# Second norm and router logits from sums taken during the output projection, a later residual, and expert weights fetched in pairs

## The chip, the cores and the metric

The kernel runs on one core of one Trainium2 chip. The metric is the device time of one execution in microseconds (us). Engines are named as in the profile: PE (TensorE matmul), PEld (its weight load), DVE (VectorE), ACT (ScalarE), POOL (GpSimd) and SP (SyncE, which here only issues DMAs).

## The reference, cut to what matters

One decoder layer for 264 tokens (256 of a prompt, 8 decode samples) with 1024 channels. A token mixer (gated DeltaNet beside a Conformer convolution) ends in an output projection; the second half is a top-4-of-32 mixture of experts:

```python
    m, ... = token_mixers(h, ...)              # ends in: return merged @ w_out, ...
    x = x + gt1 * rmsnorm(m, p['g_post_mix'][l])
    h = rmsnorm(x, p['g_pre_ffn'][l]) * (1.0 + sc2) + sh2
    f = moe(h...)                              # logits = h @ w_router + b_router; top 4; softmax; experts
    x = x + gt2 * rmsnorm(f, p['g_post_ffn'][l])
```

Each expert has a gate-up matrix of 1024x2048 and a down matrix of 1024x1024, in float32: 12 MB per expert, 403 MB for the 32. The kernel reads all of them once.

## The kernel before

Five instruction streams, one per engine, are written out by hand and meet through semaphores; there is no planner. Activations of the first half are channel-major: 8 tiles (`KD = 8`) of 128 channels by 264 tokens.

**Output projection (L603 to L610, L1208 to L1212).** PE makes the eight output tiles ("out", 0) to ("out", 7), each of 8 matmuls with 264 columns, into two PSUM banks in turn. ACT takes each: its square into `gcvT`, its value times the gain `cg[:, 1]` into `kT`. PE sums each square over channels with a matmul against ones (`square_sum`, L785 to L790).

**Residual, second norm, logits (L1694 to L1722, L1260 to L1267, L2050 to L2062).** When all eight tiles are there, ACT takes the root of the sum, DVE its reciprocal over 264 columns, and DVE scales `kT` and adds it to x in `qT`, tile by tile (`x1_ready`). ACT squares each new tile, PE sums the squares again (`square_sum(1, k)`), ACT and DVE make the second norm's factor. POOL multiplies the sum by the gain into `hT` and then by the factor (two instructions of 128x1056). PE makes the logits in four column strips of the array (L807), DVE scales them and PE turns them token-major.

**Rows for the gather.** ACT adds the shift to `hT` (L1272); PE transposes it to token-major (24 matmuls, L824); ACT copies the 264 rows and writes them to a DRAM scratch, `h2rows` (L1279 to L1281).

**Selection and tables.** DVE finds the top 4 (L1724 to L1745), PE ranks tokens within each expert (L830, L833), DVE turns ranks into one-hot masks (`one_hot`, L1771), PE multiplies them with token numbers and gates (L848), DVE writes the table of row numbers and gates (L1792 to L1795), and POOL gathers the token rows of two expert blocks with one indirect DMA into `Xg` (`gather`, L2069).

**Experts.** Blocks of 64 token slots are run one after another, one expert after another (33 blocks; one of the experts has two blocks, done at once by `both`, L954 and L974). PE transposes the gathered rows (`rows_in`, L875), ACT copies them to `XT` (`rows_up`, L1285), PE runs gate-up (L880) and down (L888). An expert's weights are six parts of 2 MB. There are eight slots for parts (four in the old `ring`, two in `spare`, two in `work`). Part number `at = 6 e + i` goes into slot `at % 8`, and SP issues its load when part `at - 8` has been used (`part_used`, L461 for experts of fixed place, L465 for placed ones). Within SP everything is in order: before the first load that reuses a slot it waits for `rows_out[1]` and loads the down biases (L482, L483).

**End.** The last blocks are placed into `yacc`, the third norm is made, and four DMAs write y.

**What sets the order around the change.** Each engine's own program order. SP issues, while the output projection runs, the router weights `wr`, the constants `cx`, the bias table `btab`, and then the parts that fill the free slots.

Of the kernel before, what the change touches and what calls it, by code (L numbers as in the profile page):

```python
# [28 lines left out]
P = 128  # L29
D = 1024  # L30
# [55 lines left out]
for _name, _n in (("iota", NT), ("strict_upper", P), ("tokid", 3), ("valid", 3), ("experts", E), ("blocks", OVF)):  # L86
# [22 lines left out]
         + [2, 0, 1, 2, 3, 0, 1, 2, 3, 0, 1, 2])  # L109
# [36 lines left out]
def build(nc, A, O):  # L146

    ctx = ExitStack()
    with ctx:
# [16 lines left out]

        phase1 = ExitStack()
# [87 lines left out]
        strip_logits = G[:, 0, 0:NT]  # L255
# [13 lines left out]
        def cxc(name):  # L269
# [14 lines left out]
        slot = [ring_slot[:, 3, :], ring_slot[:, 0, :], spare[:, 0, :], spare[:, 1, :],  # L284
                work_slot[:, 0, :], work_slot[:, 1, :], ring_slot[:, 1, :], ring_slot[:, 2, :]]
        rowbuf = [yw[:, 0, :], yw[:, 1, :], G[:, :, :].rearrange("p a n -> p (a n)")]
# [36 lines left out]
        drow_copy = sem("drow_copy"); dm_ready = sem("dm_ready")  # L323
        ln_centred = sem("ln_centred"); ln_power = sem("ln_power")
        ln_norm = sem("ln_norm"); conf_ready = sem("conf_ready")
        og_sq = sem("og_sq"); og_root = sem("og_root")
# [3 lines left out]
        h2_ready = sem("h2_ready"); cg_ready = sem("cg_ready"); router_in = sem("router_in"); h2_part = sem("h2_part")  # L330
        SAMPLES_IN, SHIFT_IN, ROOT_IN, STRIPS_IN = 1, 2, 3, 4
        SHIFT_DONE, STRIPS_DONE, LOGITS_DONE = 1, 2, 3
        in_moe = sem("in_moe")

        weights_in = [ring_in[3], ring_in[0], sem("spare_in0"), sem("spare_in1"),
                      sem("work_in0"), sem("work_in1"), ring_in[1], ring_in[2]]
        before = [16 * PLACE.count({0: 3, 1: 0, 6: 1, 7: 2}[i]) if i in (0, 1, 6, 7) else 0 for i in range(SLOTS)]
# [3 lines left out]
        hot_ready = sem("hot_ready"); tab_ready = sem("tab_ready"); novf_ready = sem("novf_ready")  # L341
# [35 lines left out]
        for at, kinds in ((-1, (("table", 0),)), (0, (("table", 1), ("gates", 0))),  # L377
                          (2, [("bias", m) for m in range(4)]), (3, [("bias", m) for m in range(4, KD)])):
            SIDE[at] = list(kinds)
# [20 lines left out]
        def turns(at):  # L400

            return at // SLOTS + 1
# [16 lines left out]
        def _(sp):  # L419
# [39 lines left out]
            def load(e, i):  # L459
                at = position(e, i) % SLOTS  # L460
                sp.dma_start(slot[at], A["experts"][e, i, :, :]).then_inc(weights_in[at], 16)  # L461

            def load_placed(owner, e, i):
                at = position(e, i) % SLOTS
                sp.dma_start(slot[at], A["experts"][bass.ds(owner, 1), i, :, :].rearrange("e p n -> p (e n)")  # L465
# [16 lines left out]
            sp.wait_ge(rows_out[1], 16)  # L482
# [1722 lines left out]
```

## Time and profile before

| | us |
|---|---|
| median of 3 runs | 1523.86 (1523.71 to 1526.58) |
| the profiled execution | 1533.19 |
| its span | 1531.4 |

| engine | busy us | share of the span |
|---|---|---|
| PE | 1392.8 | 91% |
| DVE | 598.4 | 39% |
| ACT | 282.5 | 18% |
| POOL | 68.7 | 4% |

The DMA queues moved 493.59 MB, 322 GB/s over the span. The page gives, beside the busy time of engines, a row of 40 slices of the span (38.3 us each) with the share of the 16 DMA engines that was busy; a row of the chain of waits that ended last; and groups of instructions by line. The profiled execution is 9.3 us longer than the median of the runs without a profile, so differences are worked out inside it and then taken from the median.

### The profile page before, as it was taken

Reading aid. Unit: us, or ns where it says so; the run is one execution under the profiler, and the core shown is the slowest. Engines: PE = TensorE matmul, PEld = TensorE weight load, DVE = VectorE, ACT = ScalarE, POOL = GpSimd, SP = SyncE. Lnnn points to the kernel's source line nnn. Section 1 sums busy time; section 2 is a strip of 40 time slices with the busy share of each in tenths; the row PEclk is TensorE's granted clock in tenths of the full one; section 3 lists DMA queues with packets and bytes.
Section 4 is the critical chain, followed back from the end, with each engine's and each line's share of the span. In section 5 each row is a group of like instructions: output and inputs, shape, how many; then the busy total and the mean of one; then the engine's idle time right before and its main releaser. Section 6 shows DMA issues by size and latency. Waiting matters only on the chain.

```text
span 1531.4 us, 17587 instructions
## 1 busy us (share of the span) xinstructions
PE 1392.8 (91%) x6697; PEld 751.2 (49%) x6697; DVE 598.4 (39%) x1552; ACT 282.5 (18%) x593; POOL 68.7 (4%) x65
## 2 busy tenths in 40 slices
PE   6999999999999959999989986999998888888886
PEld 3888898876777733334333332334333332233232
DVE  2556976968643243335333221212221211221123
ACT  2434311112340221111111110111111111111011
POOL 0000002204000020000000000000000000000000
PEclk8999999998999979999999998999999999999996
DMA  9634243142763919999999999999999999999990
GB/s 391 259 110 165 110 151 111 56 152 85 290 244 110 387 47 411 426 427 428 426 428 427 427 426 427 428 426 426 429 424 429 426 428 427 427 428 425 428 389 31
DMA packets 40147, 493.59 MB, mean 322 GB/s; under 512 B 6968, under 2 KB 7736, under 8 KB 10624
## 3 DMA queue, kind: packets, MB, share of 16 engines
q1 hardware_dynamic: 35760, 485.48, 76.1%
q0 software_dynamic: 2528, 4.33, 0.8%
q10 hardware_dynamic: 1776, 2.65, 0.5%
q8 instruction: 55, 0.90, 0.2%
q14 instruction: 28, 0.23, 0.0%
HBM read 488.83 MB, written 8.45 MB: 325 GB/s over the span
## 4 chain that ended last, share of the span: by engine, by line
PE 62%; DMA 29%; issue 4%; DVE 3%; ACT 1%; POOL 0%; SPq 0%; DVEq 0%; POOLq 0%; ACTq 0%
PE ps L880 15%; DMA ring<-experts_dram 14%; PE ps L535 12%; PE ps L888 9%; DMA spare<-experts_dram 7%; DMA work<-experts_dram 7%; PE ps L607 6%; PE ps L865 3%; PE ps L954 2%; PE ps L730 2%; DMA ring<-mix_dram 1%; PE ps L744 1%; PE ps L566 1%; PE ps L894 1%; PE ps L747 1%
## 5 line engine op out<-in xcount | busy, mean ns | idle before, releaser
L880 PE MATMUL ps<-ring,XT 128*64 128x512 f32 x992 | 232.4, 613 | 41.8 <-DMA ring<-experts_dram 25.6
L1925 DVE TENSOR_TENSOR hT<-ps,btab 128x256 f32<-128x256 f32 (+1 forms) x64 | 27.7, 433 | 471.1 <-PE ps L894 471.0
L535 PE MATMUL ps<-hT,ring 128*128 128x264 f32 x768 | 191.9, 398 | 1.6 <-DVE hT L1396 1.6
L880 PEld LDWEIGHTS ps<-ring,XT 128*64 128x64 f32 x992 | 69.9, 140 | 190.5 <-issue 146.6
L535 PEld LDWEIGHTS ps<-hT,ring 128*128 128x128 f32 x768 | 142.8, 193 | 24.1 <-issue 2.2
L880 PE MATMUL ps<-work,XT 128*64 128x512 f32 x512 | 116.5, 597 | 15.8 <-DMA work<-experts_dram 15.8
L1803 DVE TENSOR_TENSOR yacc<-yacc,ps 128x264 f32<-128x264 f32 x136 | 58.3, 429 | 175.0 <-PE ps L865 173.8
L880 PE MATMUL ps<-spare,XT 128*64 128x512 f32 x480 | 109.5, 597 | 17.5 <-DMA spare<-experts_dram 17.5
L888 PE MATMUL ps<-ring,AT 128*64 128x512 f32 x512 | 116.9, 598 | 0.0
L1469 DVE SCALAR_TENSOR_TENSOR cvT<-uP,pv,cvT 128x256 f32<-128x256 f32 x240 | 103.9, 500 | 0.0
L865 PE MATMUL ps<-row,yw 128*128 128x264 f32 (+1 forms) x272 | 85.4, 429 | 6.7 <-DVE slot_gate L1795 3.1
L880 PEld LDWEIGHTS ps<-work,XT 128*64 128x64 f32 x512 | 35.2, 137 | 90.0 <-issue 66.8
L880 PEld LDWEIGHTS ps<-spare,XT 128*64 128x64 f32 x480 | 32.9, 136 | 87.9 <-issue 59.5
L865 PEld LDWEIGHTS ps<-row,yw 128*128 128x128 f32 (+1 forms) x272 | 45.7, 194 | 59.6 <-issue 39.2
L1290 ACT ACTIVATE yw<-ps 64x512 f32<-64x512 f32 x62 | 36.7, 592 | 156.1 <-PE ps L888 155.7
L888 PEld LDWEIGHTS ps<-ring,AT 128*64 128x64 f32 x512 | 33.9, 136 | 61.6 <-issue 60.9
L1300 ACT ACTIVATE G<-ps 128x512 f32<-128x512 f32 x31 | 18.5, 597 | 236.1 <-PE ps L880 236.1
L607 PE MATMUL ps<-hT,ring 128*128 128x264 f32 x256 | 61.4, 396 | 0.0
L888 PE MATMUL ps<-spare,AT 128*64 128x512 f32 x256 | 58.5, 598 | 0.0
L607 PEld LDWEIGHTS ps<-hT,ring 128*128 128x128 f32 x256 | 48.9, 195 | 12.6 <-issue 4.5
L1294 ACT ACTIVATE hT<-hT 128x256 f32<-128x256 f32 x62 | 25.8, 417 | 156.5 <-DVE hT L1928 156.5
L2069 POOL DMA_INDIRECT Xg<-h2rows_dram,slot_row x17 | 17.1, 1004 | 781.2 <-DVE yacc L1803 649.1
(413 smaller groups left out, 1569.6 us busy)
## 6 DMA issues: line engine op xcount, KB each, us to landing
ring<-experts_dram SPq DMA_DIRECT2D x96, 2048.0 KB, 34.0
spare<-experts_dram SPq DMA_DIRECT2D x48, 2048.0 KB, 33.5
work<-experts_dram SPq DMA_DIRECT2D x48, 2048.0 KB, 34.6
ring<-mix_dram SPq DMA_DIRECT2D x32, 2048.0 KB, 8.8
ring<-sdn_dram SPq DMA_DIRECT2D x2, 2048.0 KB, 8.0
s_sample_dram<-ring SPq DMA_DIRECT2D x2, 2048.0 KB, 6.5
hT<-xT_dram SPq DMA_DIRECT2D x1, 1056.0 KB, 9.8
qT<-xT_dram SPq DMA_DIRECT2D x1, 1056.0 KB, 6.5
```

Source lines behind the costliest of these rows:

```text
L535: mm = pe.matmul(ps[:, n % 2, 0:NT], ring[:, PLACE[j], k, (n % CPB) * P:(n % CPB + 1) * P], hT[:, k, :], start=(k == 0), stop=(k == KD - 1))
L607: mm = pe.matmul(out[:, 0:NT], ring[:, PLACE[j], k, (x % CPB) * P:(x % CPB + 1) * P], {"pw": cvT, "out": vT}.get(kind, hT)[:, k, :], start ...
L730: mm = pe.matmul(half(2 + g)[:, h % 4, :], (bB0 if l == 0 else bA)[:, h, :], ident if l == 0 else bMT[:, h, :], start=True, stop=True)
L865: mm = pe.matmul(out[:, 0:NT], yw[0:CAP * rows, p % 2, m * P:(m + 1) * P], place[0:CAP * rows, p % 2, :], start=True, stop=True)
L880: mm = pe.matmul(ps[CAP * h:CAP * (h + 1), j, :], x, w[:, h * UW + (k % 4) * 512:h * UW + (k % 4 + 1) * 512], start=(k == 0), stop=(k == K ...
L888: mm = pe.matmul(ps[CAP * h:CAP * (h + 1), 4, :], AT[:, k, :], w[:, a * D + h * 512:a * D + (h + 1) * 512], start=(k == 0), stop=(k == KD ...
L954: mm = pe.matmul(ps[:, banks[j][h], :], XT[:, p % 2, k, :], w[:, h * UW + (k % 4) * 512:h * UW + (k % 4 + 1) * 512], start=(k == 0), stop= ...
L1290: ins = act.activation(yw[CAP * r:CAP * (r + 1), p, h * 512:(h + 1) * 512], ps[CAP * h:CAP * (h + 1), 4, :], ACT.Copy)
L1294: return act.activation(nl[:, 3, 4 * j:4 * j + 4, :], nl[:, 0, 4 * j:4 * j + 4, :], ACT.Sigmoid, scale=ALPHA)
L1469: ins = dve.scalar_tensor_tensor(out=out, in0=src, scalar=wd[:, k, j:j + 1], in1=out, op0=ALU.mult, op1=ALU.add)
L1803: ins = dve.tensor_tensor(y, y, out[:, 0:NT], ALU.add)
L1925: dve.tensor_tensor(glu, turned_in[0], bias(0), ALU.add).then_inc(chain, 1)
```

## The change

1. **Sums during the projection.** After each output tile, DVE multiplies it with x (`cross`) and adds into an accumulator; ACT squares the raw tile and the scaled tile, DVE adds both into accumulators (264 columns each). With the sum of x squared (kept as `x_sums` from the first norm) the second norm's sum is (sum of x squared) + 2 r (sum of x m) + r squared (sum of m squared), where m is the scaled tile and r the first factor, per token. The sums over channels are made by matmuls of one column.
2. **Logits in two parts.** Router weights times the gain are made by POOL (`wr2`); the product with x is made after ("out", 3), that with m after the projection. DVE combines them per token.
3. **Token-major rows without `hT`.** x is loaded again as token rows (`xrows`, 1 MB, a new DMA ahead of the spare parts), multiplied by the gain row (two matmuls of 512 columns, `gain_rows`) on DVE after tile 3; m becomes token-major by matmuls with a diagonal matrix of the gain; DVE adds the two. The shift is no longer in the rows: ACT adds it in `rows_up`, which becomes 4 instructions of 128x128 in place of one of 128x512.
4. **Residual later.** `kT` times factor and the sum into `qT` move behind the first table, `one_hot(1)` and `bias_plus_one`. SP waits for all of it (`x1_ready`) before it goes on to the expert loads, and ACT before the first block.
5. **First table split.** A job "first" makes only the row numbers; the gates follow in a job of their own.
6. **Paired transfers.** Parts 12 to 185 are loaded two at a time (`load_two`, 4 MB, 32 KB in a row per partition on both sides); each waits until both slots are used. The first 12 and the last 6 parts stay single. Slots are renumbered, so the last mixing weights go to other ring places.

```diff
-         + [2, 0, 1, 2, 3, 0, 1, 2, 3, 0, 1, 2])
+         + [2, 0, 1, 2, 3, 0, 1, 2, 0, 1, 2, 3])
...
+        singles = lambda at: at < 2 * PARTS or at >= PARTS * (E - 1)
...
+            def load_two(e, i):
+                at = position(e, i) % SLOTS
+                sp.dma_start(slot_pair[at // 2], A["experts"][e, i // 2, :, :, :]).then_inc(weights_in[at], 16)
...
             sp.dma_start(btab[:, :], A["btab"]).then_inc(in_moe, 16)
+            sp.dma_start(hrow, A["xrows"]).then_inc(in_moe, 16)
...
-            sp.wait_ge(rows_out[1], 16)
+            sp.wait_ge(x1_ready, KD)
             sp.dma_start(bdn, A["bdn"]).then_inc(in_moe, 16)
...
                     at = position(e, i)
-                    if at < SLOTS:
+                    if at < SLOTS or (not singles(at) and i % 2 == 1):
                         continue
-                    sp.wait_ge(part_used, at - SLOTS + 1)
+                    last = at if singles(at) else at + 1
+                    sp.wait_ge(part_used, last - SLOTS + 1)
...
+            def gain_rows():
+                pe.wait_ge(router_pool, PREPARED)
+                for h in range(2):
+                    mm = pe.matmul(ps[:, 6 + h, :], ones[:, :], diag[:, 4 * h:4 * h + 4, :]..., start=True, stop=True)
...
             for k in range(KD):
                 fill(("out", k))
-                if k > 0:
-                    square_sum(0, k - 1)
+                if k == 2:
+                    gain_rows()
+                if k == 4:
+                    shift_products()
+                    pe.wait_ge(in_x2, 16)
+                    logit_strip_sums(3, qT, xs8)
+                if k == 6:
+                    pe.wait_ge(router_act, X_COPIED)
+                    pe.wait_ge(router_dve, SHIFT_IN)
+                    to_tokens(TOK_X, x_strips)
+                    shift_tokens()
+            token_sums(1, square_acc, square_part).then_inc(m_ss, 1)
+            logit_strip_sums(4, kT, ms8)
+            token_sums(2, cross_acc).then_inc(m_ss, 1)
+            token_sums(3, scaled_acc).then_inc(m_ss, 1)
+            to_tokens(TOK_M, m_strips).then_inc(rl_done, 1)
+            token_major(0)
+            ...
+            token_major(1)
...
+            dve.wait_ge(in_moe, 4 * 16)
+            for k in range(KD):
+                if 0 < k < KD - 1:
+                    dve.tensor_tensor(square_acc, square_acc, square_part, ALU.add).then_inc(sum_added, 1)
+                dve.wait_ge(*taken(unit))
+                dve.tensor_tensor(kT[:, k, NPR:NT], kT[:, k, NPR:NT], cg[:, 1, k, 1:], ALU.mult).then_inc(samples_scaled, 1)
+                cross = dve.tensor_tensor(cross_part if k > 0 else cross_acc, qT[:, k, :], kT[:, k, :], ALU.mult)
+                ...
+                    dve.tensor_tensor(cross_acc, cross_acc, cross_part, ALU.add).then_inc(sum_added, 1)
+                    dve.tensor_tensor(scaled_acc, scaled_acc, scaled_part, ALU.add).then_inc(sum_added, 1)
+                if k == 3:
+                    dve.tensor_tensor(hrow[:, 0, :], hrow[:, 0, :], wide(6), ALU.mult)
+                    dve.tensor_tensor(hrow[:, 1, :], hrow[:, 1, :], wide(6), ALU.mult).then_inc(dve_chain, 1)
...
             one_hot(0)
-            take(-1)
-            dve.memset(s3[0:1, 1, 0:1], 0.0).then_inc(tab_ready, 1)
+            gate_values()
+            take_job(("table", 0))
             one_hot(1)
             bias_plus_one()
+            dve.wait_ge(rl_done, R_BC)
+            for k in range(KD + 1):
+                if k < KD:
+                    dve.tensor_tensor(kT[:, k, :], kT[:, k, :], ps[:, 3, 0:NT], ALU.mult).then_inc(dve_chain, 1)
+                if k > 0:
+                    dve.tensor_tensor(qT[:, k - 1, :], qT[:, k - 1, :], kT[:, k - 1, :], ALU.add).then_inc(x1_ready, 1)
...
-                act.activation(XT[:, p % 2, 4 * q:4 * q + 4, :], ps[:, 7, :].rearrange("p (k n) -> p k n", k=4), ACT.Copy
-                               ).then_inc(xt_ready, 1)
+                for k in range(4 * q, 4 * q + 4):
+                    ins = act.activation(XT[:, p % 2, k, :], ps[:, 7, (k % 4) * P:(k % 4 + 1) * P], ACT.Identity,
+                                         bias=shift_col[:, k:k + 1])
```

## Rows read from the trace of the kernel before

**Rows 1.** The page's 40 slices: busy tenths of the DMA engines, and GB/s.
```profile
DMA  9634243142763919999999999999999999999990
GB/s 391 259 110 165 110 151 111 56 152 85 290 244 110 387 47 411 426 427 428 426 428 427 427 426 427 428 426 426 429 424 429 426 428 427 427 428 425 428 389 31
```

**Rows 2.** Stretches: us, busy by engine, PE clock, DMA share, GB/s.
```profile
573.00:600.00 27.00, 27.00 (x131) 9.79 (x129) 7.65 (x33) 4.50 (x7) 0.00 (x0) 1.00 0.93 385
600.00:650.00 50.00, 49.84 (x232) 18.95 (x230) 18.80 (x58) 7.62 (x14) 0.99 (x1) 1.00 1.01 426
1490.00:1500.00 10.00, 9.85 (x46) 4.33 (x46) 5.77 (x15) 2.14 (x4) 0.00 (x0) 1.00 0.12 49
```

**Rows 3.** SP's issues in time: start, length of the merged run, line, transfer, count.
```profile
574.15 3.76 SPq L461 DMA_DIRECT2D ring<-experts_dram  x2
```

**Rows 4.** Chain that ended last, 520 to 570 us: start, length, what.
```profile
525.92 0.45 PE ps L788 x2
532.30 7.00 PE ps L788 x14
541.78 2.42 POOL hT L2060
549.17 4.26 PE ps L824 x24
561.01 3.58 DMA Xg<-h2rows_dram,slot_row
568.38 10.88 PE ps L880 x40
```

**Rows 5.** PE in time: start, length, line, shape, records.
```profile
522.20 3.72 PE L607 MATMUL ps<-vT,ring 128*128 128x264 f32 x16
539.22 1.10 PE L807 MATMUL ps<-hT,wr 128*32 128x264 f32 x16
1022.86 14.00 PE L954 MATMUL ps<-ring,XT 128*128 128x512 f32 x32
1476.17 3.65 PE L880 MATMUL ps<-spare,XT 128*64 128x512 f32 x16 [1.15 <-DMA spare<-experts_dram]
```

**Rows 6.** DVE in time.
```profile
535.38 0.84 DVE L1705 TENSOR_TENSOR qT<-qT,kT 128x264 f32<-128x264 f32 x1
545.02 1.65 DVE L1725 TENSOR_TENSOR r<-r,top 128x96 f32<-128x96 f32 x1
549.53 0.26 DVE L1745 TENSOR_TENSOR r<-r 128x96 f32<-128x96 f32 x1
556.60 1.09 DVE L1771 TENSOR_TENSOR hot<-cx,rk 128x256 fp32r<-128x256 f32 x3
```

**Rows 7.** ACT in time.
```profile
526.60 0.18 ACT L1211 ACTIVATE kT<-ps 128x8 f32<-128x8 f32 x1
551.17 1.02 ACT L1279 ACTIVATE yw<-ps 128x1024 f32<-128x1024 f32 x1 [2.06 <-PE ps L824]
565.87 0.60 ACT L1285 ACTIVATE XT<-ps 128x512 f32<-128x512 f32 x1 [10.81 <-PE ps L875]
```

**Rows 8.** DMA packets and main queue's share, 515 to 524, then 1527 to 1530.5 us.
```profile
DMA packets 266, 3.83 MB, mean 426 GB/s; under 512 B 32, under 2 KB 32, under 8 KB 32
q1 hardware_dynamic: 265, 3.82, 99.9%
DMA packets 567, 1.08 MB, mean 308 GB/s; under 512 B 56, under 2 KB 56, under 8 KB 567
q1 hardware_dynamic: 567, 1.08, 81.1%
```

**Rows 9.** Issue to landing (us): 496 to 530, 574 to 620, 1070 to 1090.
```profile
btab<-btab_dram SPq DMA_DIRECT2D x1, 256.0 KB, 7.4
spare<-experts_dram SPq DMA_DIRECT2D x3, 2048.0 KB, 12.5
work<-experts_dram SPq DMA_DIRECT2D x1, 2048.0 KB, 16.6
```

More of the change, by code:

```diff
@@ L376, in build @@
         SIDE = {at: [] for at in range(-1, END + 1)}
-        for at, kinds in ((-1, (("table", 0),)), (0, (("table", 1), ("gates", 0))),
+        for at, kinds in ((-1, (("first", 0), ("table", 0))), (0, (("table", 1), ("gates", 0))),
                           (2, [("bias", m) for m in range(4)]), (3, [("bias", m) for m in range(4, KD)])):
@@ L659, in _ @@
             columns(3)
+            pe.wait_ge(m_root, 2)
+            for t, (t0, m) in enumerate(TILES):
+                mm = pe.matmul(sums(0)[0:m, t:t + 1], sq[0:1, 0, t0:t0 + m], ones[0:1, 0:1], start=True, stop=True)
+            mm.then_inc(m_ss, 1)
             for n in range(C_QK, C_U):
@@ new lines, in to_tokens, with shift_tokens @@
+            def to_tokens(at, strips_copy):
+                for t, (t0, m) in enumerate(TILES):
+                    mm = pe.matmul(ps[0:m, 5, at + E * t:at + E * (t + 1)], strips_copy[:, t0:t0 + m], strip_sum,
+                                   start=True, stop=True)
+                return mm
+            def shift_tokens():
+                pe.wait_ge(router_dve, SHIFT_IN)
+                for t, (t0, m) in enumerate(TILES):
+                    out = ps[0:m, 5, TOK_SHIFT + E * t:TOK_SHIFT + E * (t + 1)]
+                    if t < 2:
+                        pe.matmul(out, ones[0:1, :], shift_logits[0:1, :], start=True, stop=True)
+                    else:
+                        pe.matmul(out, ident[0:1 + NDE, 1:1 + NDE], shift_logits, start=True, stop=True)
@@ L791, in _, with token_sums @@
+            def token_sums(i, *parts):
+                for t, (t0, m) in enumerate(TILES):
+                    for src in parts:
+                        mm = pe.matmul(sums(i)[0:m, t:t + 1], src[:, t0:t0 + m], ones[:, 0:1],
+                                       start=(src is parts[0]), stop=(src is parts[-1]))
+                return mm
             for k in range(KD):
                 fill(("out", k))
-                if k > 0:
-                    square_sum(0, k - 1)
-            square_sum(0, KD - 1)
@@ new lines, in token_major @@
+            def token_major(t):
+                for k in range(KD):
+                    mm = pe.matmul(ps[:, (6, 3)[t] + k // 4, (k % 4) * P:(k % 4 + 1) * P], kT[:, k, t * P:(t + 1) * P], diag[:, k, :],
+                                   start=True, stop=True)
+                mm.then_inc(tm_done, 1)
+            pe.wait_ge(router_dve, SS_IN)
+            token_major(0)
+            pe.wait_ge(router_pool, COEF_IN)
+            pe.matmul(ps[:, 2, 352:352 + 2 * NDE], ones[0:NDE, :], coef8.rearrange("p i b -> p (i b)"),
+                      start=True, stop=True).then_inc(rl_done, 1)
@@ L843, in side @@
                     out = ps[:, side_bank(i), :]
-                    if kind == "table":
+                    if kind == "first":
+                        pe.wait_ge(hot_ready, 1)
+                        for pair in range(GRP // 2):
+                            for t, (t0, m) in enumerate(TILES):
+                                mm = pe.matmul(out[:, 2 * pair:2 * pair + 2],
+                                               hot[0:m, 0, t, 2 * pair:2 * pair + 2, :].rearrange("p e n -> p (e n)"),
+                                               tg[0:m, t, 2 * pair:2 * pair + 2, 0], start=(t == 0), stop=(t == 2))
+                    elif kind == "table":
                         pe.wait_ge(hot_ready, x + 1)
+                        if x == 0:
+                            pe.wait_ge(gate_ready, 2)
                         for pair in range(GRP // 2):
@@ L901, in weights @@
                 at = position(e, i)
[L902 removed]
+                pe.wait_ge(*arrival(at))
                 return slot[at % SLOTS]
@@ L1007, in _ @@
             side(-1)
+            pe.wait_ge(router_pool, RDIAG_IN)
+            for t, (t0, m) in enumerate(TILES):
+                mm = pe.matmul(ps[:, 3, t0:t0 + m], ones[0:m, :], rdiag[0:m, t0:t0 + m], start=True, stop=True)
+            mm.then_inc(rl_done, 1)
             rows_in(0, 0)
```

371 lines of the change are left out of this document (240 added, 131 removed).

## The prediction

> **What bounds the kernel now.** The first thing to read is the page's row of slices. From the sixteenth slice on the DMA engines are full and move 426 to 428 GB/s, until the last slice but one [rows 1]. Before that they are mostly half idle, with a dip to 47 GB/s in the fifteenth slice (536 to 574 us). So the expert half is bound by the stream of weights, although PE is busy beside it: in a 50 us stretch PE and DMA are both full [rows 2], and near the end PE waits 1.15 us for a part before it works 3.65 us on it [rows 5]. The second view is SP's queue. Eight slots hold the first eight parts; the ninth is issued at 574.15 [rows 3], and the stream ends some 1.2 us after 1490 (12% of ten us) [rows 2]. 184 parts of 2.097 MB at 427 GB/s need 904 us, and 574.15 + 904 = 1478; the gathered token rows (264 x 4 of 4 KB, 4.3 MB, 10 us) bring it to 1488, against the 1491 seen. The stream has no hole once it runs. What ends the kernel is therefore when the ninth load is issued, how fast the stream runs, and a tail of 40 us behind it. The third view, the chain of waits, shows what holds the ninth load: the serial stretch from the end of the last output tile (525.9) to the first expert matmul (568.38), and then 5.8 us until PE has used up part 0 [rows 3, 4]. A microsecond taken from it comes back whole at the end; work that moves under the stream is free. So there are two terms: the start of the stream, and its rate.
>
> **Part 1, the output projection gets longer.** A tile takes 3.56 us of PE (8 matmuls of 264 columns; the row's 3.72 with the last one's tail), a square sum 0.45 [rows 4, 5]. Seven square sums between tiles go: -3.1. New on PE: two gain matmuls of 512 columns; a 512-column matmul takes 14.00/16 = 0.87 [rows 5], two records to a matmul, so 1.75. Eight shift products, 0.64 by their place in the old chain (I take it as at most the 1.1 of the strip matmuls). The strips against x are the old 1.10 [rows 5] plus eight 8-column ones, 0.5. Six small turns, 1.7 at the old ones' 0.28 each. Together 5.7, net +2.6. Two stalls come with them. (a) DVE's loop starts only when `wr`, `cx`, `btab` and the new 1 MB of token rows are there: `btab`, issued at 496.8, landed 7.4 later, at 504.2 [rows 9], and 1 MB more at 427 GB/s is 2.5, so 506.7. POOL's product for the router weights waits for that too and takes 0.7, and PE waits for POOL at the gain rows: the third tile ends at 505.4, POOL is done at 507.4 to 507.6, a stall of 2.2. (b) The shift products wait for DVE's two multiplications of 128x1024 from PSUM: ACT takes 1.02 for one such read [rows 7], I take 1.15 for DVE, and they come behind the three sums of tile 3 (1.3) and its scaling (0.2), some 5 us after the tile; PE reaches the wait 3.5 after it: a stall of 1.6, with the bounds 0 and 3. In the other tiles DVE needs 0.35 to 0.43 for each of four 264-column operations and ACT 1.4 to 1.5, about 2 us beside 3.56 of PE, so neither holds PE. The last tile then ends at 525.8 + 2.6 + 2.2 + 1.6 = 532.2 to 532.7; I take 532.7, 6.9 later than before. Bounds 3 and 11.
>
> **Part 2, the chain behind it gets shorter.** Time from the end of the last tile, L. Gone are the second run of square sums (7.00), two reciprocals of 264 columns, the wait for the residual (its tiles cost 1.1 each), and POOL's two products (2.42 each) [rows 4, 6]. In their place: ACT's last square at L+0.5; six one-column sums at 0.2 to L+1.9; strips against m to L+3.5; six more sums to L+4.7 (DVE's three additions for the last tile end at L+2.8 and don't hold them); three turns to L+5.6; four tiny DVE steps of 0.2 and ACT's root beside them; logits ready at L+7.1. Before, they were ready at 544.3, which is L+18.5. That is 11.4 less. The selection took 5.2; one operation of it took 1.65 where its twin takes 0.26 [rows 6], in the time in which POOL's second product still ran (544.2 to 546.6). POOL now has only small pieces there, so I count 4.1: selection at L+11.2. DVE then adds the two token-row tiles, 2.3, while PE ranks, 2.1 (POOL's eight sample steps and PE's transposes end at L+7.5 to L+8 and hold nothing). Ranks to one-hot 2.25 (1.09 of it the masks [rows 6]): L+15.8. The row-number job: PE 1.2, DVE 0.35, POOL's start 0.9: the gather at L+18.3, and 3.58 for it [rows 4]: L+21.9. Rows were written 3 us earlier, and the gates' five steps lie under the gather. Before, this point was L+38.8. Two turns of the gathered rows (1.1 each) and two copies: the copy was 0.60 [rows 7] and is now four of 128x128. The row for 128x8 is 0.18, that for 128x512 0.60, so each of the four lies between, and overlapped they take some 1.1: +0.45 twice. First expert matmul at L+26.6 instead of L+42.6.
>
> Sum: 16.0 shorter from L, L later by 6.9, so 9.1 earlier: experts at 559.3, part 0 used at 565.1 instead of 574.15. Bounds 4 and 13.
>
> **Part 3, the residual behind the first table.** DVE: gates and table to L+20.4, masks 1.1, bias 0.3, then eight pairs at 1.1 [rows 6] plus 0.4: L+31.0. SP can't issue the ninth load before that; part 0 is used at L+32.4. So the residual is hidden by 1.4 us. If DVE is later than that, the stream starts later by as much, one for one. Queued behind SP's wait are the bias load and every further part; behind ACT's wait is the first copy of gate values, due 4 us later. The new ring places cost nothing: the last mixing weights are issued one step later, at 433 to 450, and the first use of the projection's is at 494.6.
>
> **Part 4, pairs.** 174 of the 192 parts go in 87 pairs, 87 x 9.8 = 855 us of stream. Does a longer row move faster? Two rows bound a packet's fixed time. In the weight stretch, 9 us x 16 engines x 0.999 over 266 - 33 large packets is 0.617 us for 16,384 B; in the output stretch 3.5 x 16 x 0.811 over 511 packets is 0.089 us for 2,112 B [rows 8]. A line through them has 37 ps per byte and 10.7 ns per packet. Rows of the mixing weights, in the kernel 2 KB pieces that follow each other, already go as packets of 16 KB, so I expect 32 KB packets here. Half the packets then save 87 x 8 x 10.7 ns = 7.4 us (8 rows per engine and pair). Bounds: 0 if packets stay at 16 KB, 10 at the upper end for the reading error of the two rows, and 2 of loss, since nothing shows such a packet. I take 7.4.
>
> The Trainium skill bears on this ("DMA: Bandwidth & Descriptors", Where 436 GB/s comes from): the port fabric gives 435.2 GB/s at most. The trace's 427 is 98.1% of that; by the rule 855 us could lose at most 16, so 7.4 is inside. The same page (Why small descriptors are slow) has about 3 cycles of fixed cost per packet; as an estimate by that page, on the 512 beats of a 16 KB packet this is 0.6%, and halving it would save 2.5 us instead of 7.4.
>
> A pair has a price at the end: its first half can be used only when both have landed. Of the last paired expert the down pair lands when its second part did, and PE has two parts (7.3) and the small work between them (1.8) to do at once, where it had done one early. I follow PE with 3.65 a part from there: part 3 of the last expert ends 1.0 later than before. +1.0, bounds 0 and 3. SP's wait for two free slots costs nothing as long as a load's second part is issued over 2 x 4.9 + 2 = 11.8 before it lands: the shortest such times are 12.5 early in the stream and 16.6 behind the double expert [rows 9].
>
> **Sum.** 9.1 + 7.4 - 1.0 = 15.5. The profiled execution's 1533.2 becomes 1517.7; the median of the runs without a profile is 9.3 lower, 1523.9, and becomes 1508.4.
>
> **Rivals.**
> *Packets don't get cheaper.* For it: no row shows a packet above 16 KB, and the stream is at one rate from start to end, whatever else runs. Against: the fit above. Then 9.1 - 1.0 = 8.1, 1516.
> *The start moves little.* The projection is delayed at more points (DVE's loop has the late start, PE has four new waits), or the residual ends after part 0. For it: the margin of 1.4 in part 3, and two stalls that I could only estimate. Against: every one of them has slack of a tile. With the upper bound for L (11 instead of 6.9) and 2 us for SP's wait 3.0 is left; with the pairs 9.4 is gained: 1514.5.
> *Pairs starve the stream (slower).* Early in the stream and behind the double expert a load is issued only 12.5 to 16.6 before it lands [rows 9]. If PE is slower per part than I think, or the pair lands in one piece later, each pair is issued a part (3.65 to 7.0 for the double expert [rows 5]) too late, and the engines idle. It decides from an issue-to-landing time of 11.8 downwards. Ten pairs before 700 us at 3.65 less the margin of 0.7, and six behind the double expert at 7.0 less its 4.8, are 30 + 13 = 43 us: 1551 at the worst, and at half of that 1530. For it: the early margin is 0.7. Against: the early parts to number 11 stay single, the margin grows by 0.6 with every part, and in the steady stretch it is 17 us.
>
> **How the numbers follow.** Forecast 50%, packets no cheaper 27%, little from the start 14%, starved 9%. The forecast's own bounds (start 4 to 13, pairs 0 to 10) give 1501 to 1519. The range takes in the first two rivals and leaves out the starved case and half of the tails: 1501 to 1520. A measurement of this kernel can tell about 0.2%, 3 us. Faster than 1520.8: the first three cases but for a few per cent, 0.85; within 3 us 0.06; slower 0.09.
>
> **What would show it.** Last output tile's end at 529 to 537. Logits of all tokens about 7 us behind it, the first gather about 18, the first expert matmul about 27, at 559. The ninth load at 565 with PE, not DVE, as its releaser; if it is DVE's addition into `qT`, part 3's margin was wrong. The DMA rows at 430 to 431 GB/s and half as many packets; at 427 the pair term is nought. No slice under 425 between 600 and 1450. The tail behind the stream longer by 1. The prediction is wrong if the time is above 1520, and its mechanism is wrong if the stream starts later than 570.

## The result and the profile after

The changed kernel took 1517.8 us (median; 1511.2 to 1520.0), beside 1523.0 us of the kernel before. The ratio, which compares the averages of the runs, is 0.9958, with the interval 0.9942 to 0.9974: 0.4% faster. By the medians the gain is 5.3 us. A later comparison of the same two files gave 0.9945 (0.9923 to 0.9968). The forecast was 1508.4, a gain of 15.5. The direction and the range held; the size did not, the forecast gain is about three times the measured one.

The profiled execution of the changed kernel took 1520.0, with a span of 1517.9. That of before had taken 1533.2. The two profiled executions alone would say that 13.2 us were gained, close to the forecast; the medians say 5.3. Most of this section and of the next is about that gap.

First the page of the changed kernel: the slices of DMA, GB/s, and packets.

```profile
DMA  9634343132654939999999999999999999999990
GB/s 390 266 111 162 116 153 112 56 124 99 270 223 160 375 122 421 430 433 430 429 428 431 433 428 431 429 432 417 393 431 430 430 432 429 430 432 430 429 422 36
DMA packets 27762, 494.62 MB, mean 326 GB/s; under 512 B 5592, under 2 KB 6360, under 8 KB 9248
```

Against [rows 1] the slices of the stream read 428 to 433 GB/s instead of 424 to 429, with 27,762 packets instead of the 40,147 of the page before: the 32 KB packets are there. One thing is new: the slices of 417 and 393 (1025 to 1101 us), a dip in the middle of the stream.

SP's issues of the changed kernel, a selection (start, length of the merged run, line, transfer, count):

```profile
458.23 0.34 SPq L486 DMA_DIRECT2D s_prompt_dram<-S  x1
560.97 0.34 SPq L524 DMA_DIRECT2D yw<-bdn_dram  x1
566.12 3.76 SPq L492 DMA_DIRECT2D ring<-experts_dram  x2
1045.64 0.33 SPq L505 DMA_DIRECT2D spare<-experts_dram  x1
1065.38 0.33 SPq L505 DMA_DIRECT2D work<-experts_dram  x1
1072.40 0.33 SPq L505 DMA_DIRECT2D ring<-experts_dram  x1
1513.08 2.71 SPq L558 DMA_DIRECT2D y_dram<-yacc  x4
```

The ninth load is issued at 566.12, where [rows 3] has 574.15. The bias load sits behind SP's wait for the residual, so the residual was done at 560.97, and 5.1 us were to spare. From 1045.64 to 1065.38 SP issues nothing: the pair for `work` has to wait until the double expert's down pair has been used. That is the dip in the slices.

PE of the changed kernel, a selection (start, length, line, operation, records, and in brackets the idle time before with what ended it):

```profile
508.37 1.98 PE L836 MATMUL ps<-gcvT,ones 128*128 128x512 f32 x4 [1.62 <-POOL gcvT L2249]
518.94 0.60 PE L845 MATMUL ps<-wr,adaT 128*9 128x32 f32 x15 [1.47 <-DVE ps L1867]
529.01 3.83 PE L650 MATMUL ps<-vT,ring 128*128 128x264 f32 x16
554.89 1.11 PE L983 MATMUL ps<-cv,Xg 128*128 128x128 f32 x4
559.73 1.97 PE L988 MATMUL ps<-ring,XT 128*64 128x512 f32 x4 [1.23 <-ACT XT L1413]
1443.83 1.94 PE L988 MATMUL ps<-ring,XT 128*64 128x512 f32 x8 [2.54 <-DMA ring<-experts_dram]
1485.93 3.65 PE L996 MATMUL ps<-ring,AT 128*64 128x512 f32 x16
1490.97 1.91 PE L973 MATMUL ps<-row,yw 64*128 64x264 f32 x6 [1.39 <-ACT yw L1419]
1492.82 0.71 PE L1134 MATMUL ps<-hT,ones 128*128 128x264 f32 x2
1495.69 1.25 PE L973 MATMUL ps<-row,yw 64*128 64x264 f32 x2
```

Read it with [rows 4, 5]. The first two rows are the two stalls that the new projection brings (1.62 and 1.47). The third is the last output tile, which ends at 532.84. The first expert matmul is at 559.73, where the chain of before had it at 568.38. Near the end the wait for a pair has grown from the 1.15 of [rows 5] to 2.54. A matmul has two records. In the last two rows one matmul of 264 columns takes 0.71 and then 1.25: there the clock has halved. The stretch from 1500 to 1505 shows it (us, busy by engine, PE clock, DMA share, GB/s; a clock of 1.00 is 2.4 GHz, 0.50 is 1.2 GHz):

```profile
1500.00:1505.00 5.00, 5.00 (x11) 2.37 (x10) 0.86 (x2) 1.06 (x3) 0.00 (x0) 0.50 0.00 0
```

### The profile page after: what moved, and what is told of

Same layout as the page of the kernel before. It is cut to its first block, busy times and chain, and to the rows that moved or that the text cites. A ratio compares the mean times of both kernels' runs of the same rounds, so it can differ in the third digit from the quotient of the medians.

```text
span 1517.9 us, 17703 instructions
## 1 busy us (share of the span) xinstructions
PE 1396.4 (92%) x6783; PEld 763.1 (50%) x6783; DVE 610.1 (40%) x1604; ACT 298.3 (20%) x691; POOL 64.0 (4%) x68
## 2 busy tenths in 40 slices
DMA packets 27762, 494.62 MB, mean 326 GB/s; under 512 B 5592, under 2 KB 6360, under 8 KB 9248
## 4 chain that ended last, share of the span: by engine, by line
PE 35%; DMA 26%; DVE 1%; issue 1%; ACT 0%; SPq 0%; DVEq 0%; ACTq 0%
PE ps L988 17%; DMA work<-experts_dram 10%; DMA ring<-experts_dram 10%; PE ps L996 9%; DMA spare<-experts_dram 6%; PE ps L973 3%; PE ps L1062 2%; PE ps L1002 1%; PE ps L1082 1%; PE ps L983 1%; PE ps L956 1%; PE ps L1134 1%; PE ps L967 0%; DVE yacc L1987 0%; DVE yacc L2191 0%
## 5 line engine op out<-in xcount | busy, mean ns | idle before, releaser
L1413 ACT ACTIVATE XT<-ps,cg 128x128 f32<-128x128 f32 x136 | 38.9, 368 | 99.7 <-PE ps L983 99.7
## 6 DMA issues: line engine op xcount, KB each, us to landing
spare<-experts_dram SPq DMA_DIRECT2D x6, 2048.0 KB, 15.7
```

The lines of the kernel that those rows point to most:

```text
L1413: ins = act.activation(XT[:, p % 2, k, :], ps[:, 7, (k % 4) * P:(k % 4 + 1) * P], ACT.Identity, bias=shift_col[:, k:k + 1])
```

## Where the time is: five events

To compare executions I take five events out of each trace: M, SP's store of the prompt's state (before the changed code); N, the ninth load; D, the start of the last down matmuls; Y, the store of the output; and the span. M is the execution's own start, N - M the chain up to the stream, D - N the stream, Y - D the tail. These are differences of issue rows as shown above, worked out for every kernel of the study:

```
kernel                          M       N-M      D-N      Y-D    span
before                        458.62   115.53   924.04   28.35   1531.4
before, profiled anew (e5)    451.44   115.48   924.29   21.21   1517.2
changed                       458.23   107.89   919.81   27.15   1517.9
changed, profiled anew (e6)   455.03   108.22   919.81   27.29   1515.2
e1 changed, all single        457.57   108.26   925.00   21.20   1516.9
e2 changed, pairs of 16 KB    454.90   108.24   929.52   21.20   1518.7
e3 changed, middle single     456.94   108.29   919.65   27.02   1516.7
e4 before, 8 KB packets       451.33   115.58   937.46   28.14   1537.3
e7 changed, tail filled       455.72   108.19   922.11   21.30   1512.2
e9 before, tail filled        454.47   115.45   924.30   21.30   1520.4
e8 best                       457.00   104.80   921.32   21.30   1509.3
e10 best, all single          456.09   104.83   924.98   21.31   1512.1
e11 best, the change's pairs  455.74   104.80   919.83   21.31   1506.5
```

N - M and D - N are steady: N - M within 0.4 us for one way of making the start, and both within 0.35 between two traces of one kernel. There is an exception: e7 differs from the change only in the tail, and its D - N is 2.3 longer, so one D - N can be off by that much. M takes values over 7 us, whatever the kernel, and the tail takes one of two, 21 or 27 to 28. A single trace draws both.

## The experiments

**e1: the change without pairs.** Every part goes by itself, from the new layout in DRAM.

```diff
-        singles = lambda at: at < 2 * PARTS or at >= PARTS * (E - 1)
+        singles = lambda at: True
```

> The changed kernel with every part loaded alone (2 MB, 16 KB packets): the front half of the change without pairs. The change gave 15.3 us under the profiler's eye less some, 13.5 in span (1531.4 to 1517.9), but 5.3 in the runs without a profile (1523.0 to 1517.8). Theory A (the shorter packet time is mostly the profiler's own cost per packet; unprofiled, pairs save little and lose 4 us in a hole of the stream at 1060 to 1070): unprofiled time 1523.0 - 8.0 = 1515, two to three us faster than the change; profiled span 1531.4 - 8 = 1523. Rival B (the pairs' saving of 7.4 is real without a profile too, and the front half gives less than its trace says): unprofiled 1521 to 1524, slower than the change by 3 or more.

Measured: 1517.4 us, ratio 0.9954 (0.9937 to 0.9971), span 1516.9: level with the change. Neither theory had this pair of numbers. The stretch D - N is 925.0, so the pairs do take 5.2 us from the stream, but this kernel's tail is 21.20 and the change's is 27.15: what the pairs gave was lost behind the stream.

**e2: pairs, but of 16 KB packets.** The two halves of a pair lie apart in DRAM; one load still fetches both.

```diff
-                sp.dma_start(slot_pair[at // 2], A["experts"][e, i // 2, :, :, :]).then_inc(weights_in[at], 16)
+                sp.dma_start(slot_pair[at // 2], A["experts"][e, i // 2, :, :, :].rearrange("a p n -> p a n")).then_inc(weights_in[at], 16)
...
-    experts = np.ascontiguousarray(experts.reshape(E, PARTS // 2, 2, P, 2 * UW).transpose(0, 1, 3, 2, 4))
+    experts = np.ascontiguousarray(experts.reshape(E, PARTS // 2, 2, P, 2 * UW))
```

> The changed kernel, pairs kept as one DMA of 4 MB, but the two parts lie one after the other in DRAM, so each row is 16 KB again: only the packet size goes back. Theory A: profiled stream at 427 GB/s and profiled span 7 to 8 us above the change (1525); unprofiled within 3 us of the change (1518 to 1521). Rival B: unprofiled 7 to 8 above the change as well (1525).

Measured: 1521.4 us, ratio 0.9977 (0.9954 to 1.0001), span 1518.7. It is 3.6 slower than the change, and 9.7 slower in D - N, with the same issues and waits. The two fit together by the tail, which is 21.20 here and 27.15 in the change. Not all of the 9.7 is the packets themselves: behind the double expert the stream of e2 stands longer than the change's (157 GB/s from 1060 to 1070, where the change has 257). Against e1, with packets of the same size, pairs make D - N 4.5 longer; most of that lies around the double expert, as the landings below show. A small part is an event near the end, in PE of e2:

```profile
1449.48 3.41 PE L988 MATMUL ps<-ring,XT 128*64 128x512 f32 x8 [2.23 <-DMA ring<-experts_dram]
```

The same eight records take 1.94 in the change (its row at 1443.83). PE waited 2.23 us for a pair, and behind the wait it ran at 1.2 GHz for a while: the granted clock from 1450 to 1460 is 0.84 in e2 and 1.00 in the change.

**e3: the pairs around the double expert single.**

```diff
-        singles = lambda at: at < 2 * PARTS or at >= PARTS * (E - 1)
+        singles = lambda at: at < 2 * PARTS or PARTS * 15 <= at < PARTS * 19 or at >= PARTS * (E - 1)
```

> The changed kernel with the parts of four experts around the double one (places 15 to 18) loaded alone, all others in pairs. If the hole of 4 us in the stream at 1060 to 1070 comes from a pair's wait for the second part of the double expert, it is gone: no ten us under 425 GB/s, and the time 4 us below the change, profiled (1514) and unprofiled (1513.5). Rival: the hole has another cause (the overflow pass, a gather) and stays: time as the change, within 1.

Measured: 1517.4 us, ratio 0.9941 (0.9914 to 0.9967). The stretch from 1060 to 1070, in the change and then in e3 (us, busy by engine, PE clock, DMA share, GB/s):

```profile
1060.00:1070.00 10.00, 10.00 (x37) 3.71 (x37) 0.00 (x0) 1.08 (x2) 0.00 (x0) 1.00 0.67 257
```

```profile
1060.00:1070.00 10.00, 10.00 (x48) 3.35 (x46) 0.80 (x3) 1.56 (x3) 0.00 (x0) 1.00 1.02 430
```

The hole is gone, and D - N is 919.65 where it was 919.81; the medians are 1517.4 and 1517.8. The 4 us that were expected back did not come. A hole of a third of ten microseconds, in a stretch that the forecast called bound by DMA, is not seen in the time at the end. What became of it is told further down.

**e4: the kernel before with 8 KB packets.** The other direction: each load of a part is made of two 8 KB rows per partition.

```diff
-                sp.dma_start(slot[at], A["experts"][e, i, :, :]).then_inc(weights_in[at], 16)
+                sp.dma_start(slot[at].rearrange("p (a n) -> p a n", a=2), A["experts"][e, i, :, :, :].rearrange("a p n -> p a n")).then_inc(weights_in[at], 16)
```

> The kernel before with each part's rows cut in two in DRAM, so packets are 8 KB and there are twice as many: what a packet costs, measured from the other side. By the fit of the trace (10.7 ns per packet, 184 parts, 8 more packets per engine each) it is 15.7 us slower, in the profile (span 1547). Theory A: unprofiled 3 to 8 us slower (1526 to 1531). Rival B: unprofiled 15.7 slower too (1539).

Measured: 1543.9 us, ratio 1.0122 (1.0090 to 1.0153), 20 us slower than before. The stretch from 1200 to 1300, first of e4, then of e1 with 16 KB:

```profile
1200.00:1300.00 100.00, 83.84 (x382) 30.10 (x378) 17.52 (x49) 13.21 (x24) 1.98 (x2) 1.00 1.01 421
```

```profile
1200.00:1300.00 100.00, 86.05 (x396) 30.82 (x394) 19.52 (x55) 15.22 (x36) 1.98 (x2) 1.00 1.01 427
```

D - N grows by 13.2 to 13.4 against before, 9.0 ns for each of the 8 further packets per engine and part (184 parts); 15.7 us were expected. The rest of the 20 us is in line with the long tail, which this trace has (28.14), but only this one trace was taken. The theory that packets cost only while a profile is taken (A) fell: the times without a profile show the cost in full.

**e5 and e6: both kernels again, unchanged.** No edit. They test theory C, that the first profiled execution of before was not typical, and that the 9.3 us between it and the median were the draw of one execution and not a constant.

> The kernel before, unchanged, for a second profiled execution of it. Comparing traces of the same instructions (the kernel before and its 8 KB variant), the PE clock fell in different places: in the first trace of before two stretches are slow that other executions have fast, 360 to 370 us (granted clock 0.55, 7 us) and the tail from 1505 on (0.50 against 1.00, 6 to 7 us). Theory C (the missing part of my forecast is that the profiled execution of before had both slow, while its usual execution has one of them fast): this trace shows at least one of the two fast, and its time is 3 to 13 us under 1533. Rival D (the profiler itself adds the 9 us): 1533 again, with the same two slow stretches. Time ratio 1.000 within 0.2%.

> The changed kernel, unchanged, for a second profiled execution and more times. Theory C: another pattern of slow stretches, time within 1511 to 1521, and the part of the trace without them as in the first: ninth load 107.9 us after the prompt state is written out, 923.5 us from there to the last down product. Both theories expect the median at 1517 to 1518 (ratio 0.996).

Measured: before has span 1517.2 in this trace, 14.2 less than in the first, with the same instructions. The expectation had 3 to 13 us less; it was a little more. The ratio of the kernel to itself was 1.0012 (0.9991 to 1.0033), yet the medians of its two groups of runs, 12 and 18, were 1527.8 and 1523.8: a median of such runs can be off by some us too. The changed kernel has 1515.2. C holds in substance: both slow stretches of the first trace are fast in the second. Two stretches of before show where the 14.2 are, 360 to 370 and 1505 to 1510. In the first trace of before:

```profile
360.00:370.00 10.00, 8.21 (x24) 5.97 (x25) 10.00 (x23) 1.19 (x2) 4.32 (x2) 0.55 0.00 0
1505.00:1510.00 5.00, 5.00 (x10) 2.00 (x8) 0.86 (x2) 1.13 (x3) 0.00 (x0) 0.50 0.00 0
```

and in the second:

```profile
360.00:370.00 10.00, 10.00 (x60) 8.23 (x58) 9.54 (x26) 1.44 (x3) 5.34 (x1) 0.97 0.32 97
1505.00:1510.00 5.00, 1.26 (x5) 0.51 (x4) 3.12 (x3) 0.90 (x2) 0.00 (x0) 1.00 0.00 2
```

The third number from the end of a row is the granted clock: 0.55 against 0.97, and 0.50 (1.2 GHz) against 1.00 (2.4 GHz). M comes 7.2 earlier and the tail is 7.1 shorter; N - M and D - N are the same within 0.25.

**e7: the change with its tail filled.** Three matmuls into a PSUM bank that nobody reads stand in PE's 1.39 us wait before the last combines.

```diff
+            for _ in range(3):
+                pe.matmul(ps[:, 0, 0:NT], ones[:, :], qT[:, 0, :], start=True, stop=True)
```

> The changed kernel with three matmuls of 264 columns into an unused bank in the 1.39 us in which PE waits for ACT's last copy behind the last down product (their result is not used). If that wait is what lets the clock fall in the tail, the clock stays 1.00 there and the tail from the last down product to the y store is 21.2 us as in two of the traces, not 27.2: median 3 to 6 us under the changed kernel (1512 to 1515). If the clock falls whatever PE does there: time unchanged (1517.8 plus or minus 1).

Measured: 1513.5 us, ratio 0.9911 (0.9885 to 0.9936): some 4 us less than the change. PE of e7 in the tail, a selection:

```profile
1486.02 3.65 PE L996 MATMUL ps<-ring,AT 128*64 128x512 f32 x16
1489.60 1.60 PE L1138 MATMUL ps<-qT,ones 128*128 128x264 f32 x6
1491.13 1.94 PE L973 MATMUL ps<-row,yw 64*128 64x264 f32 x6
1493.64 0.71 PE L973 MATMUL ps<-row,yw 64*128 64x264 f32 x2
1495.57 0.71 PE L1134 MATMUL ps<-hT,ones 128*128 128x264 f32 x2
```

Down matmuls start within 0.1 us of the change's; the wait is filled; and a matmul of 264 columns stays at 0.71 instead of going to 1.25. The tail is 21.30 instead of 27.15. The gain in the median is 3.4 to 4.3 (against 1516.9 and 1517.8), not 6. D - N rose by 2.3 in this trace. Part of that is PE's clock behind a pair's wait of 2.53 us at 1443, as in e2 (3.12 for the eight records); 1.0 of it was there before, as part 41 landed 172.8 after N and not 171.8.

**e9: the kernel before with the same filling.**

> The kernel before with the three matmuls in the tail (result not used). From the last down product to the y store its two traces took 28.35 and 21.21 us. Theory C: the tail is fast in every execution now, 21.3, the times of 1527 to 1535 become rare, and the median falls by 2 to 6 us (1518 to 1522), less than in the changed kernel if the old tail was fast more often. Rival: nothing changes, 1523.8.

Measured: 1523.3 us, ratio 0.9989 (0.9970 to 1.0009). Against before's 1523.7 the median hardly moved, where 2 to 6 us were expected; the highest run was 1526.8, where before has runs up to 1533.6. All runs on record say how usual the long tail is. Of 79 runs of the kernel before, 26 lie above e9's highest. Of 13 runs of the changed kernel, 11 lie above 1514.9, e7's highest. The short tail was thus before's usual one already, and the long one is the change's. With both tails filled the change is worth 1523.3 - 1513.5 = 9.8 us by the medians and some 12 by the ratios, not 5.3.

**e8, e10, e11: a better kernel.** All three take the changed kernel and fill the tail; give the 1 MB of token rows a semaphore of their own, which DVE waits for only where it first adds them; and place the shift products one output tile later. The diff is cut to two of the edits. The kernels differ in the pairs: e8 has the double expert and the one behind it single, e10 all parts single, e11 the pairs of the change.

```diff
-            sp.dma_start(hrow, A["xrows"]).then_inc(in_moe, 16)
+            sp.dma_start(hrow, A["xrows"]).then_inc(in_c, 16)
...
-                if k == 4:
+                if k == 5:
```

> The changed kernel with four repairs: the token-row load has a semaphore of its own, so that the sums' loop starts without it (PE stall of 1.6 at the gain rows gone); the shift products and the strips against x come one tile later (stall of 1.5 gone); the parts of the two experts at and behind the double one are loaded alone (4 us hole); and the three matmuls in the tail. Expected: ninth load 3 us earlier against the prompt state's store (105), no hole at 1060, last part 1 to 4 us earlier from the ninth load: 4 to 7 us under the changed kernel without the tail's effect (1511 to 1514), 1507 to 1510 with it. Rival: what is taken from the projection comes back in a later wait: 1517.

> The repaired kernel (1509.35) with every part loaded alone. What pairs are worth once the other terms are out of the way. By the traces' distance from the ninth load to the last down product (925 alone, 921 in the repaired kernel) it is 3 to 5 us slower: 1512 to 1514. Rival (pairs save nothing in the median, as the all-single variant of the changed kernel was level with it): 1509.

> The repaired kernel with the change's own pairs, 12 to 185. If the hole in the stream at 1060 to 1070 costs what it takes (4 us): 1513. If it only idles the DMA engines that are ahead, while the slowest engine goes on (the sixteen landings of one load lie 13 us apart at the end without the hole and 5 to 6 with it): level with the repaired kernel within 1, 1508 to 1510.

Measured: e8 1509.3 us, ratio 0.9890 (0.9869 to 0.9912); e10 1514.4, 0.9932 (0.9908 to 0.9956); e11 1510.5, 0.9904 (0.9873 to 0.9935). PE of e8 around the place of the first stall:

```profile
503.66 1.88 PE L836 MATMUL ps<-gcvT,ones 128*128 128x512 f32 x4
505.37 10.84 PE L650 MATMUL ps<-vT,ring 128*128 128x264 f32 x48
516.15 0.60 PE L845 MATMUL ps<-wr,adaT 128*9 128x32 f32 x15
```

Neither stall is left (no bracket on the gain rows nor on the shift products), and N - M is 104.8 instead of 108.2. e10 against e11 is the net worth of the pairs on one base: 5.2 us in D - N, 3.9 in the medians. e11 still has its hole, and so has e8, whose expectation was that none is left; the stretch from 1050 to 1060 of e11, then 1050 to 1070 of e8 (columns as above):

```profile
1050.00:1060.00 10.00, 9.92 (x31) 4.84 (x31) 2.04 (x5) 1.44 (x5) 0.99 (x1) 1.00 0.70 296
```

```profile
1050.00:1060.00 10.00, 9.92 (x31) 5.08 (x30) 2.04 (x5) 1.14 (x4) 0.99 (x1) 1.00 0.84 356
1060.00:1070.00 10.00, 10.00 (x44) 3.06 (x42) 0.00 (x0) 1.68 (x3) 0.00 (x0) 1.00 0.84 331
```

The single parts of e8 end one load too early to close it: the load that waits for the double expert's down pair is itself a pair, of the second expert behind the double one. So e11 beside e8 says nothing about the price of a hole; the two are level in the median, and D - N is 1.5 shorter in e11. Both beat both kernels; e8 is 1.1% under before and 0.5% under the change.

## What a hole in the stream costs

One load is carried by 16 DMA engines. The trace has the landing of each engine's share; from these I worked out how far the first and the last engine lie apart:

```
median us between the first and the sixteenth landing of one load of weights
           600-700  900-1000  1040-1070  1070-1110  at the end
before        2.2      6.3        7.7        8.3       13.1
e1            2.2      6.5        9.0        8.9       14.7
e3            2.6      6.3        8.3        8.3       13.9
changed       2.4      5.4        8.2        1.8        5.6
e2            2.3      6.7        9.5        2.2        5.8
e8            2.5      6.9        8.3        2.1        6.2
```

In an unbroken stream the engines drift apart, to some 14 us after 900. A load can be used when its last share is there, so the stream is as long as its slowest engine needs. In the hole the engines that are ahead stand still longer than the slow one, and the spread falls from 8.2 to 1.4 with the first load behind it. The last landing of a part, counted from N, tells what the hole costs (parts by their number; the hole is before part 109):

```
us from N to the last landing of part    41       95      119      149      191
e1 single, 16 KB                        172.4    443.0    562.8    712.4    922.5
e3 no hole, 32 KB pairs elsewhere       172.1    440.3    560.0    708.6    917.1
changed, hole, 32 KB                    171.8    440.0    562.0    709.6    917.3
e2 deeper hole, 16 KB pairs             173.8    444.1    568.9    717.4    926.4
```

So the slowest engine does lose time in the hole: behind it the change is 2.0 us later than e3. By the end of the stream this is 0.2. e3 carries twelve pairs fewer for it, 0.9 us by e4's price of a packet (an estimate: 96 packets per engine at 9.0 ns), so the hole itself costs about 1 us at the end. The same shows at 16 KB: from part 95 to 119 e2 takes 5.0 longer than e1, and 2.2 less from there to the end. The time that comes back goes with the small spread; why the slowest engine is then quicker is not shown by these runs. "Full" in [rows 1] was right; that every idle microsecond would delay the end by one was not.

The Trainium skill ("DMA: Bandwidth & Descriptors", iDMA fabric) says, beside a measurement of two kinds of traffic, that a bulk load goes at the pace of its slowest engine, and marks its explanation of that case as unconfirmed. The changed kernel's trace agrees for a plain load: PE starts on it at 1443.83, when the last share landed, 5.1 us behind the first.

## Right and wrong, by the steps of the prediction

**The carry from the profiled execution to the median: the step that failed.** The prediction took its sum to the profiled 1533.2 and then subtracted 9.3 as if it were a constant of profiling. It was not: e5 has 1519.1 for a profiled execution of the same kernel, 4.7 under the median of 1523.8. The 1533.2 held a late M (458.6) and the long tail (28.35). The changed kernel's own first trace drew nearly the same two, which is why its profiled time, 1520.0, came within 2.3 of the forecast for it and its median did not. What the change does to the median is N - M and D - N, and the tail as it usually is: -7.5 - 4.3 + 6 = -5.8, by the table (usual tails: 21.2 for before, as e9 shows; 27 for the change, as e7 shows). Measured were -5.3 and, in a later comparison, -6.9. Of the 10.2 us that are missing from the forecast gain of 15.5, the tail is 6, the start 1.6 and the stream 2.1.

**The tail from the last down matmuls on was +6 by the usual tails, where the forecast had nothing.** Its +1.0 for pairs that come late is a term before those matmuls, in D - N. The 6 come from the clock in PE's tail, on which the prediction had no term. All three traces with the change's 32 KB pairs and an unfilled tail have 27.0 to 27.3; those with single parts have 21.2 (e1, e5) or 28.1 to 28.4 (before, e4), and e2, with 16 KB pairs, 21.2. The same wait of 1.39 us stands before the last combines in e1, and there the clock stays. So the 32 KB pairs go with the long tail more often; what decides is not settled by these runs. Shown is that with the wait filled the tail is short in all five traces (e7 to e11).

**The start, forecast 9.1, was 7.3 to 7.6** (115.5 to 107.9 and 108.2). Part 1: the last tile ended at 532.84, forecast 532.7. That agreement has two errors in it that cancel: the projection began 1.3 us later than counted from before's trace (495.90 for 494.61, though M was 0.4 earlier), and the stalls were 1.62 and 1.47 for 2.2 and 1.6. The late begin is a stretch at the lower clock ahead of the projection, which the forecast put at nothing; before, then changed:

```profile
473.95 5.33 PE L607 MATMUL ps<-cvT,ring 128*128 128x264 f32 x16
473.74 6.84 PE L650 MATMUL ps<-cvT,ring 128*128 128x264 f32 x16
```

The granted clock from 473 to 480.5 is 0.77 before and 0.54 in the change. In e6 this stretch is as before's (5.24), and the loss lies behind the last tile instead, where the granted clock from 532 to 540 is 0.61 and not 1.00; changed, then e6:

```profile
537.58 2.05 PE L911 MATMUL ps<-gcvT,kT 128*128 128x128 f32 x16
533.60 3.78 PE L911 MATMUL ps<-gcvT,kT 128*128 128x128 f32 x16
```

Part 2: the gather was at L + 18.3, as forecast, though the logits were ready at L + 6.3 for 7.1. The first expert matmul came at 559.73 (559.3). Part 0 was used 6.4 behind it, forecast 5.8, so 566.12 for 565.1. Of the 8.0 us between the two traces' ninth loads, 0.4 was the earlier M.

**The residual, forecast to end 1.4 before its due time, had 5.1.** DVE needed 5.6 for the eight pairs of operations and not 9.2; it began on them 0.8 later than forecast. Its cost was nothing, as forecast.

**The stream, forecast 7.4 less 1.0, was 4.2 to 4.5** (924.0 and 924.3 to 919.8), and 5.2 on one base (e10, e11). The 10.7 ns per packet came from a line through two row sizes, one of 2 KB, far from the packets in question; that it came out near is in part luck. Two estimates from the runs: e4 gives 9.0 ns, and between parts 41 and 95 the change is 2.4 us quicker than e1 with 216 fewer packets per engine, 11 ns. For 87 pairs that is 6.3 to 7.7, with the 7.4 inside. Taken with the 5.2 net, the price of a pair is 1.1 to 2.5, forecast 1.0. Another 0.8 is no matter of pairs: with single parts D - N is 925.0 in the new kernel and 924.2 in the old one (e1 beside before). The rival "packets not cheaper" fell with e2 and e4. The Trainium skill's 3 cycles a packet ("DMA: Bandwidth & Descriptors", Why small descriptors are slow) had given an estimate of 2.5 us; the trace has 5.2 net, so the measurement decides against that figure here. Its ceiling of 435.2 GB/s stood: the highest slice is 433.

**The rival "pairs starve the stream"** had its place right: SP issues nothing for 19.7 us behind the double expert, and the hole is there. "No slice under 425 between 600 and 1450" was wrong (417, 393). Its price was over-stated: 43 us at the worst in the forecast, 2.0 behind the hole and 0.2 at the end of the stream in the runs (changed beside e3), about 1 with e3's fewer pairs counted.

## What to carry to other kernels

Take forecasts to an interval between two events of the trace that the change lies between, and compare the intervals; a profiled execution as a whole is one draw, here of a spread of 14 us, and its distance to the median is no constant. When a stretch is bound by a stream over many DMA engines, look at the last landing of a load and not at the mean share: a hole costs what the slowest engine loses in it, and part of that may come back. And where PE waits a microsecond or two in a serial tail, three matmuls of no use in that wait were worth as much in the changed kernel (4 us) as the pairing of all transfers (3.9). In the kernel before, whose tail was mostly short already, they gave 0.3.

## What was not expected of the hardware

- One program, the same instructions: the granted clock was 0.55 or 0.97 in the same ten microseconds, and the tail ran at 1.2 or at 2.4 GHz behind the same wait of 1.39 us. Together 14.2 us of the span. Runs of the kernel before on one chip spread as far (24 runs, 1521.3 to 1535.3).
- Row size matters above 8 KB: 421 GB/s with 8 KB packets, 427 with 16 KB, 430 to 432 with 32 KB. The step down makes the stream 13.2 to 13.4 us longer (20 in the median of the kernel), the step up 5.2 shorter, net of the pairs' own price (3.9 in the median).
- Sixteen engines on the same loads drift from 2.2 to 13 us apart within 900 us, and a short hole brings them back to 1.4. Two us that the slowest of them loses there are down to 0.2 some 355 us later.
- In kernels with pairs PE sometimes lost its clock behind a wait of 2.2 to 2.5 us for a pair (3.41 in e2 and 3.12 in e7 for eight records), and sometimes not (1.94 in the change). Over whole executions the granted clock was 0.956 to 0.965 in the change and 0.974 to 0.979 with single parts (e1).
